# Second-block FFN up-projections as seven half-size products (one Strassen level), with the down-projection in three groups

## What was changed

In the four FFNs of the second block, pairs 2 to 21 are computed by one level of Strassen's method. The weight block of a pair (1024 features by a gate tile and an up tile) and the activations (1024 features by 512 tokens) are each cut into 2 x 2 blocks; the eight block products become seven, P1 to P7, each of 4 k-tiles x 3 matmuls of 256 columns. Three of the activations' four sums are made once for each FFN and a fourth replaces one block of the activations; the four sums of weight blocks (V1 to V4) are made for each pair on VectorE, and they are split into high and low like weights. Results of the products are joined by ScalarE copies and VectorE adds. The units run in sequence over two slots, with the last two products of a unit put between the first ones of the next. The 22 hidden tiles are made in groups of 6, 8 and 8; after each group its share of the down-projection is run and added to the residual, so only 8 hidden tiles are kept. The norm's squares for the first four tiles, taken along the 22-tile down-projection before, come in the last group.

```diff
+GROUPS = ((0, 6), (6, 14), (14, 22))
+FS_C = FT + len(GROUPS) * KT // 2
...
+                def product(p, j):
+
+                    c, u, e = c0 + unit_chunk(j), j % 2, part_run * N_UNITS + j - 2
+                    if p == "P1":
+                        pe.wait_ge(lo_split, 2 * c + 1)
+                        pe.wait_ge(group_free, g0 + j - 1)
+                    elif p == "P5":
+                        pe.wait_ge(S("up_part"), 4 * FT + 2 * e + 1)
+                    elif p == "P6":
+                        pe.wait_ge(S("up_part"), 4 * FT + 2 * e + 2)
+                        pe.wait_ge(S("v_hi"), act_mark(part_run, "P1", j))
+                    elif p == "P3":
+                        pe.wait_ge(S("v_hi"), act_mark(part_run, "E", j))
+                    elif p == "P7":
+                        pe.wait_ge(S("v_hi"), act_mark(part_run, "U2", j))
+                    elif p == "P4":
+                        pe.wait_ge(lo_split, 2 * c + 2)
+                        pe.wait_ge(up_joined, 2 * FT + 2 * e + 2)
+                    if j == 2 and p in ("P4", "P5", "P6", "P7"):
+                        pe.wait_ge(S("x_mix"), 2 * MIXES * part_run + MIXES + {"P5": 1, "P6": 2, "P7": 3, "P4": 5}[p])
+                    dst = tail_of(u)[:, LO_TOKENS] if p == "P2" else tail_of(u)[:, HI_TOKENS] if p in ("P5", "P3") else base_of(u)
+                    opens = p in ("P1", "P2", "P5")
+                    w_hi, w_lo = block_split({"P1": "A1", "P2": "A2", "P3": "V4", "P4": "A22", "P5": "V1", "P6": "V2", "P7": "V3"}[p], u)
+                    for k in range(KT // 2):
+                        col = slice(k * P, k * P + P)
+                        x_hi, x_lo = moving(p, k)
+                        pe.matmul(dst, w_hi[:, col], x_hi, start=opens and k == 0, stop=False, skip_group_check=True)
+                        pe.matmul(dst, w_hi[:, col], x_lo, start=False, stop=False, skip_group_check=True)
+                        mm = pe.matmul(dst, w_lo[:, col], x_hi, start=False, stop=k == KT // 2 - 1, skip_group_check=True)
+                    mm.then_inc(half_done if p == "P2" else chunk_done if p == "P4" else S("prod"), 1)
...
+                for r, units in enumerate(UNITS):
+                    k = GROUPS[r][1] - GROUPS[r][0]
+                    for j in units:
+                        product("P1", j)
+                        if j > units[0]:
+                            product("P7", j - 1)
+                        product("P2", j)
+                        product("P5", j)
+                        if j > units[0]:
+                            product("P4", j - 1)
+                        product("P6", j)
+                        product("P3", j)
+                    down(r, 0, 0, k - 3)
+                    product("P7", units[-1])
+                    down(r, 0, k - 3, k - 1)
+                    product("P4", units[-1])
+                    down(r, 1, 0, k - 1)
+                    down(r, 0, k - 1)
+                    down(r, 1, k - 1)
+                    for m in range(2, KT - (r == 2)):
+                        down(r, m)
+                down_last()
...
             with pe.Fori(0, LAYERS) as l:
                 c0, g0, n = C_L + l * LAYER_C, G_L + l * LAYER_G, 5 + 3 * l
-                ffn(c0, g0, n, l, 2 + 2 * l, "done")
-                mixer2(l, c0 + FF_C, n + 1)
-                ffn(c0 + FF_C + M2_C, g0 + FF_G + M2_G, n + 2, l, 3 + 2 * l, l)
+                grouped_ffn(c0, g0, n, l, 0, "done")
+                mixer2(l, c0 + FS_C, n + 1)
+                grouped_ffn(c0 + FS_C + M2_C, g0 + FF_G + M2_G, n + 2, l, 1, l)
                 sums(n + 2, l, 1)
...
+                def high_a(j):
+
+                    u = j % 2
+                    act.wait_ge(w_in[u][0], 8 * (c0 + unit_chunk(j) - u) + 16)
+                    act.copy(high_a12(u), raw_a12(u)).then_inc(hi_split, 1)
...
+                def base_copy(p, j):
+
+                    act.wait_ge(S("prod"), pe_mark(part_run, p, j))
+                    act.copy(sq[:, j % 2, LO_TOKENS if p == "P1" else HI_TOKENS], base_of(j % 2)).then_inc(S("v_hi"), 1)
+
+                def end_copy(j):
+
+                    act.wait_ge(S("prod"), pe_mark(part_run, "P5", j))
+                    act.wait_ge(hid_lo, run * FT + j - 1)
+                    act.copy(xf[:, j % 2, HI_TOKENS], tail_of(j % 2)[:, HI_TOKENS]).then_inc(S("v_hi"), 1)
...
+                    for j in units:
+                        if j > units[0]:
+                            gate_out(j - 1)
+                        base_copy("P1", j)
+                        if j + 1 in units:
+                            high_a(j + 1)
+                            high_v(0, j + 1)
+                        else:
+                            split_half(d, 0, 0, n_cols)
+                        end_copy(j)
+                        if j + 1 in units:
+                            high_v(1, j + 1)
+                            high_a22(j + 1)
+                        else:
+                            split_half(d, 0, 1, n_cols)
+                        if j > units[0]:
+                            hid_high(j - 1)
+                        base_copy("P6", j)
...
+                        elif m == SHIFT:
+                            act.wait_ge(mu_summed, n - 4)
+                            act.mul(mu[:, :], stat, 1.0 / (SHIFT * P)).then_inc(mu_ready, 1)
+                        elif m == SHIFT + 1:
+                            for k in range(SHIFT):
+                                act.wait_ge(xc_ready, SHIFT * (n - 5) + k + 1)
+                                square(n, k, h[:, k, :])
+                        elif m == 6:
+                            square_of(n, 4)
+                            square_of(n, 5)
+                        elif m == 7:
+                            for v in range(2):
+                                tail_square(n, 6, v)
+                            tail_square(n, 7, 0)
...
+                def sum_v31(j):
...
+                    n = block_tiles(u)
+                    dve.tensor_tensor(wst[:, u, 0, :].rearrange("p (a b) -> p a b", a=2), work_a[:, n + 6:n + 7, :].broadcast_to([P, 2, T]),
+                                      work_a[:, n + 3:n + 8:4, :], ALU.add).then_inc(S("v_sum"), 1)
+
...
+                def sum_v2_v4(j):
...
+                    dve.tensor_tensor(v_raw("V2", u), v_raw("V1", u), raw_a12(u)[:, 0, :], ALU.add).then_inc(S("v_sum"), 1)
+                    dve.wait_ge(S("v_sum"), 3 * unit(j) + 2)
+                    dve.tensor_tensor(v_raw("V4", u), v_raw("V2", u), raw_a12(u)[:, 1, :], ALU.add).then_inc(S("v_sum"), 1)
...
+                def low_a(j):
...
+                    dve.tensor_tensor(low_a12(u), raw_a12(u), f32(high_a12(u)), ALU.subtract).then_inc(lo_split, 1)
...
+                def low_v(m, j):
...
+                    dve.tensor_tensor(wl[:, u, m, :], wst[:, u, m, :], f32(wh[:, u, m, :]), ALU.subtract).then_inc(S("up_part"), 1)
...
+                def gate_joined(j):
+
+                    s = j % 2
+                    dve.wait_ge(S("prod"), pe_mark(part_run, "P3", j))
+                    dve.wait_ge(S("v_hi"), act_mark(part_run, "U2", j))
+                    dve.tensor_tensor(sq[:, s, :], sq[:, s, :], tail_of(s), ALU.add).then_inc(up_joined, 1)
+
+                def high_tokens(j):
+
+                    s = j % 2
+                    dve.wait_ge(S("prod"), pe_mark(part_run, "P7", j))
+                    dve.tensor_tensor(xf[:, s, HI_TOKENS], xf[:, s, HI_TOKENS], base_of(s), ALU.add).then_inc(up_joined, 1)
+                    dve.wait_ge(up_act, run * FT + j + 1)
+                    dve.wait_ge(up_joined, 2 * FT + 2 * unit(j) + 2)
+                    dve.scalar_tensor_tensor(xf[:, s, HI_TOKENS], sq[:, s, HI_TOKENS], -0.5, xf[:, s, HI_TOKENS], ALU.mult, ALU.mult)
+
+                def low_tokens(j):
+
+                    s = j % 2
+                    dve.wait_ge(chunk_done, c0 + unit_chunk(j) + 1)
+                    dve.scalar_tensor_tensor(xf[:, s, LO_TOKENS], sq[:, s, LO_TOKENS], -0.5, base_of(s), ALU.mult, ALU.mult).then_inc(group_free, 1)
...
+                def mixed(t):
+                    b11, b12, b21, b22 = (h[:, k:k + 4, v] for k in (0, 4) for v in (LO_TOKENS, HI_TOKENS))
+                    if t == 1:
+                        dve.tensor_tensor(mixed_raw(1), b11, b12, ALU.subtract).then_inc(S("x_mix"), 1)
+                    elif t == 2:
+                        dve.wait_ge(S("x_mix"), 2 * MIXES * part_run + 1)
+                        dve.scalar_tensor_tensor(mixed_raw(2), mixed_raw(1), -1.0, b22, ALU.mult, ALU.subtract).then_inc(S("x_mix"), 1)
+                    elif t == 3:
+                        dve.tensor_tensor(mixed_raw(3), b22, b12, ALU.subtract).then_inc(S("x_mix"), 1)
+                    else:
+                        dve.wait_ge(S("x_mix"), 2 * MIXES * part_run + 2)
+                        for v in range(2):
+                            tiles = slice(2 * v, 2 * v + 2)
```

(233 more changed lines are left out.)

172 lines of the change are left out of this document (162 added, 10 removed).

## The program it belongs to

```python
def _swiglu(h, w_gu, w_down):
    gate, up = jnp.split(h @ w_gu, 2, axis=-1)
    return (jax.nn.silu(gate) * up) @ w_down

def second_block(x, ...):
    alpha = (2 * DEPTH) ** 0.25
    for l in range(DEPTH):                 # DEPTH = 2
        x = _layer_norm(alpha * x + 0.5 * _swiglu(x, ffn_w_gu[l, 0], ffn_w_down[l, 0]), ln_g[l, 0], ln_b[l, 0])
        mix = _token_mixers(x, w_in[l], ...)
        x = _layer_norm(alpha * x + mix, ln_g[l, 1], ln_b[l, 1])
        x = _layer_norm(alpha * x + 0.5 * _swiglu(x, ffn_w_gu[l, 1], ffn_w_down[l, 1]), ln_g[l, 2], ln_b[l, 2])
    return x
```

## Baseline

| | us |
|---|---|
| median of 3 runs | 3468.67 (3467.92 to 3469.31) |
| span of the profiled execution | 3466.1 |
| TensorE matmul busy | 3338.3 (96%) |
| TensorE weight load busy | 2760.7 (80%) |
| VectorE busy | 1787.2 (52%) |
| ScalarE busy | 1399.9 (40%) |
| share of TensorE in the chain that ended last | 84% |
| share of VectorE in that chain | 9% |

### One profiled run, no edit

The page is one execution under the profiler, slowest core; times in us unless marked ns, Lnnn a source line. Parts: engine busy times, 40 slices in busy tenths (PEclk is TensorE's granted clock), DMA queues, the critical chain, the costliest instruction groups (busy, mean ns, idle before and its releaser), DMA issues.

```text
span 3466.1 us, 46913 instructions
## 1 busy us (share of the span) xinstructions
PE 3338.3 (96%) x17496; PEld 2760.7 (80%) x17496; DVE 1787.2 (52%) x2538; ACT 1399.9 (40%) x2137; POOL 12.7 (0%) x13
## 2 busy tenths in 40 slices
PE   7999999999999999999999999999999999999997
PEld 6898888888788888888866778888888876688886
DVE  6573566537766534333586553335333567563335
ACT  5323344326544324222467442224222456642224
POOL 0000000000000000000000000000000000000000
PEclk9999999999999999999999999999999999999998
DMA  3110232222222222223211122222222211022223
GB/s 133 66 31 31 87 100 96 97 92 92 91 97 97 97 93 97 97 97 96 83 43 39 43 79 97 97 97 89 97 97 97 75 61 45 26 80 96 95 98 101
DMA packets 87432, 287.82 MB, mean 83 GB/s; under 512 B 9712, under 2 KB 11760, under 8 KB 86768
## 3 DMA queue, kind: packets, MB, share of 16 engines
q1 hardware_dynamic: 87136, 284.03, 24.6%
q0 software_dynamic: 144, 1.71, 0.1%
HBM read 283.61 MB, written 2.10 MB: 82 GB/s over the span
## 4 chain that ended last, share of the span: by engine, by line
PE 84%; DVE 9%; ACT 3%; issue 3%; DMA 1%; DVEq 0%; ACTq 0%; SPq 0%
PE gb L588 24%; PE gb L589 24%; PE gb L590 24%; PE gb L1256 2%; DVE wl L2038 2%; PE pm L1293 1%; PE pm L1273 1%; DVE rinv L2068 1%; DMA wst<-in_weights 1%; ACT wh L1417 1%; DVE work_a L2671 1%; DVE h L2054 1%; DVE xl L2092 0%; ACT work_a L1912 0%; DVE sq L2721 0%
## 5 line engine op out<-in xcount | busy, mean ns | idle before, releaser
L588 PE MATMUL gb<-xh,wh 128*128 128x512 f32 (+1 forms) x3168 | 1193.0, 377 | 51.9 <-DVE xl L2092 27.1
L589 PE MATMUL gb<-xl,wh 128*128 128x512 f32 (+1 forms) x3168 | 1170.6, 369 | 0.0
L590 PE MATMUL gb<-xh,wl 128*128 128x512 f32 (+1 forms) x3168 | 1170.2, 369 | 0.0
L2038 DVE TENSOR_TENSOR wl<-wst,wh 128x1024 fp32r<-128x1024 f32 (+2 forms) x584 | 643.4, 1115 | 439.2 <-ACT wh L1417 433.1
L1417 ACT CAST wh<-wst 128x1024 fp32r<-128x1024 f32 (+2 forms) x584 | 552.3, 960 | 594.5 <-DMA wst<-in_weights 594.0
L588 PEld LDWEIGHTS gb<-xh,wh 128*128 128x128 f32 x3168 | 607.5, 192 | 187.5 <-issue 54.4
L589 PEld LDWEIGHTS gb<-xl,wh 128*128 128x128 f32 x3168 | 608.2, 192 | 98.1 <-issue 4.8
L590 PEld LDWEIGHTS gb<-xh,wl 128*128 128x128 f32 x3168 | 607.7, 192 | 98.5
L588 PE MATMUL gb<-hid,wh 128*128 128x512 f32 (+1 forms) x1268 | 467.4, 369 | 2.0 <-DVE wl L2038 1.2
L590 PE MATMUL gb<-hid,wl 128*128 128x512 f32 (+1 forms) x1268 | 463.8, 366 | 0.0
L589 PE MATMUL gb<-hid,wh 128*128 128x512 f32 (+1 forms) x1268 | 463.7, 366 | 0.0
(11 more groups left out here) (402 smaller groups left out, 2950.5 us busy)
## 6 DMA issues: line engine op xcount, KB each, us to landing
wst<-in_weights SPq DMA_DIRECT2D x408, 512.0 KB, 3.3
wst<-in_weights SPq DMA_DIRECT2D x86, 384.0 KB, 2.9
wst<-in_weights SPq DMA_DIRECT2D x84, 320.0 KB, 2.9
h<-in_x_t SPq DMA_DIRECT2D x2, 1024.0 KB, 6.0
out_t<-h SPq DMA_DIRECT2D x8, 256.0 KB, 2.2
tab<-in_first SPq DMA_DIRECT2D x1, 1984.0 KB, 14.9
tab<-in_second POOLq DMA_DIRECT2D x1, 1666.0 KB, 7.4
wst<-in_weights SPq DMA_DIRECT2D x6, 256.0 KB, 2.6
```

Source lines behind the costliest of these rows:

```text
L588: pe.matmul(dst, w_hi, x_hi, start=start, stop=False)
L589: pe.matmul(dst, w_hi, x_lo, start=False, stop=False)
L590: return pe.matmul(dst, w_lo, x_hi, start=False, stop=stop)
L2038: dve.tensor_tensor(wl[:, s, m, a], wst[:, s, m, a], f32(wh[:, s, m, a]), ALU.subtract).then_inc(lo_split, 1)
```

## A guess before measuring

The prediction took TensorE to bound the kernel where the change acts. Terms of -60, +24 (starts), +24 (ends) and +2 us (group changes) sum to -10 us, 3458 us, 8 times in 10 between 3425 and 3495.

## Measured

New time over old: 0.9966, so close to no change.

The kernel took 3458.89 us (median of 6 runs, 3455.14 to 3463.05) against 3469.72 us before (6 runs): a ratio of 0.9966, 95% interval 0.9956 to 0.9976. The profiled execution spans 3458.0 us against 3466.1. Single runs spread over 6.6 us before and 7.9 us after, so a difference of a microsecond between two medians says little.

A forecast was written before the change was run, and what follows sets the result against it.

The forecast's parts named there:

- Shorter products: In the up-projection, a pair of tiles goes from 10.83 us to 10.08 us as seven products; 80 units save 60 us.
- No steady loss: Inside the units, VectorE needs an estimated 9.3 us of each 10.08 us and keeps up, with little slack.
- the feared other side: VectorE's waits stretch its unit from 9.3 to 10.9 us, the 60 us saving goes, 3510 us; slower had chance 0.30.
- The starts: At each FFN's start, late VectorE work ahead of unit 2 and a late second split cost about 6 us, 24 in all.
- the wait ahead of the first unit: At an FFN's start, VectorE has some 14 us of work ahead of unit 2, against 9.5 us until TensorE wants it.
- the second weight split comes too late: In the first unit of each FFN, a late second split; counted within the starts' about 6 us an FFN.
- The ends: At each FFN's end, fewer matmuls behind the sums and squares crowding shorter tiles cost about 6 us, 24 in all.
- Fewer matmuls behind the sums: At each FFN's end, 12 matmuls (1.4 us) follow the sums of the first half, where 48 (5.8 us) did.
- the squares crowding into shorter tiles: In each FFN's last tiles, now shorter, the norm's squares crowd; counted within the ends' about 6 us an FFN.
- Group changes: At the changes between the three groups of the down-projection, a cost of 2 us in all.

## Review

### Why the prediction was right in its sum and wrong in some of its steps

The prediction was 3458 us; 3458.89 us was measured. Its sum was -60 (shorter products), +24 (starts of the FFNs), +24 (their ends), +2 (changes between the three groups) = -10 us; read from the traces it is -64.1, +32.9, +16.9, +5.1 = -9.2 us. That the total is so near is luck: the products gave 4.1 us more, the starts cost 8.9 and the group changes 3.1 us more, the ends 7.1 us less, and these cancel.

**The main cause.** One Strassen level saves 64 us of TensorE time in 80 units, and 55 us of it are lost: 50 where TensorE waits, at the two edges of each FFN, for work of VectorE and for ScalarE copies behind it, and 5 at the group changes. At the start VectorE has the mixing of the activations on top of the plain pairs' products and the first unit's weight sums. With that mixing cut to slivers, on VectorE and ScalarE, and the order as it was, the kernel took 3441.45 us, 17.4 us less. At the end fewer matmuls are left to cover the chain of the next norm.

**Shorter products: right, 4 us too small.** The prediction took 0.226 and 0.12 us a matmul from the trace of before, and 0.12 is what the units run at (585 matmuls in 70 us). The pair was priced at 10.83 us; by the starts of matmuls inside the FFN it is 48 x 0.2267 = 10.88, and 80 times 0.05 us is the difference.

**No steady loss: right.** VectorE was put at 9.3 us of each 10.08 us unit; it takes 8.6 us and idles about 0.95 us until TensorE is through. So the feared other side, a VectorE unit stretched to 10.9 us by its waits, did not come.
**The starts: right in kind, 24 us against 32.9.** The term had two parts. The first, the wait ahead of the first unit, was expected at 4.5 us (14 us of VectorE work against 9.5 us); it is 4.9 us in the last FFN and 21.4 us over the four. The instructions that the prediction listed add up to about 13 us by its own rows; the trace has 14.3, with the low part of the first hidden tile and a 0.76 us wait for ScalarE ahead of it, so part of that nearness is luck. One FFN was taken for all four, and the third lost 3 us more, most of it 2.66 us in which VectorE idled ahead of the mixing at the turn of its loop.

The second part, that the second weight split comes too late, was right too: product P6, which needs it, started 6.2 us after the first product instead of 4.3 in three of the four FFNs, and 6.7 in the other, where the clock was low longest. What the sum had left out is P3, the product behind it, which lost another 0.9 us in three FFNs, and less in the one where P6 was latest, to a ScalarE copy standing behind VectorE's weight sums of the next unit. Together that is 2.9 us an FFN, where the sum had about 1.5.

The list of waits shows almost nothing of the late split, 0.32 us in one FFN, because TensorE came late itself. After the wait its granted clock stood at 0.50 (1.2 GHz), and the matmuls came 0.21 us apart instead of 0.12. That took 1.4 to 2.4 us of the first 24 matmuls, yet P3 started 8.5 us after the first product in every FFN: the slow clock filled time in which TensorE would have waited for VectorE anyway. The kernel with the mixing in slivers shows the same: where its clock stayed at 1.00, in three FFNs, TensorE waited 0.6 us for the second split, and in the fourth, with the clock at 0.50, it did not; the first 26 products took 1.8 us beyond 26 x 1.44 us in all four. This is read from the traces; no run changed the clock alone. The Trainium skill, "TensorE: Matmul & The Clock Gate", section "HAM oscillation — how this bites in real kernels", describes a kernel whose bursts of matmuls, parted by waits, each begin throttled and pay for it again. The trace agrees that the clock falls once in each FFN, with the 0.50 above, and shows no price for it here.

The order of the work was not the cause. With the weight sums of the first unit moved ahead, and the mixing kept, the first wait fell from 4.7 to 1.4 us in the last FFN and 4.3 us came back at P6 through ScalarE's queue; the time was 3461.66 us. Only taking the mixing away shortened it. Whether a better order could win a part back stays open.

**The ends: right in kind, 24 us against 16.9, and one step wrong.** The term had two parts. Fewer matmuls behind the sums that start the next norm (12 instead of 48) were to cost about 4.4 us an FFN, and that is what came: TensorE's wait behind them grew by 4.3 us in each of the four, and the tails grew by 3.3 to 5.0 us. The step that failed is the other part, about 1.6 us an FFN from the squares crowding into shorter tiles: ahead of the sums that read squares TensorE has no idle time above 0.15 us behind any of the four FFNs, before or after, and in the last FFN from the sums to the end of the span it is 32.9 us in both kernels. That the chain from the sums sets the end, and not TensorE, was shown by giving TensorE 2.9 us more to do behind them in every FFN: the time stayed at 3457.68 us, and sums to end of span stayed at 32.9 us.

**Group changes: 5.1 us against 2**, a term that the prediction gave no working for. It is read as what is left of the account and was not tested by a run; TensorE's list of waits has 3.0 us of it, 0.75 us in each FFN, as waits for residual adds.

### What to carry to other kernels

Price a cheaper inner loop by the distance between matmul starts, and then walk the two edges: list what the helper engine must finish between the last input and the first new product, and what TensorE work was hiding a serial chain at the end. Here the loop kept all of its 64 us and the edges took back 50 of it.

A wait that is moved by reordering can come back at the next consumer as long as the helper engine has the same work to do, sometimes through another engine's queue. And before a loss is put down to the slow clock behind a wait, look at what the next products wait for. In the kernel after they would have waited for VectorE anyway, and the distance from the first product to P3 was 8.5 us however long the clock stood at 0.50. A list of waits understates such a late helper.
